# A two-layer hybrid block: where the RWKV decay products, the attention output norm and the key factor stand in the engines' order

### What does this kernel compute?

```python
def diff_attn_branch(q, k, v, lp, layer, pos, ctx_k, ctx_v):
    ...
    o = diff_attend(q, k_all, v_all, lam)                 # 4 heads x 64 values
    o = rmsnorm(o, lp['att_onorm_g']) * (1.0 - lam_init)
    return o.reshape(b, s, ATT_WIDTH), k, v

# rwkv_branch, for each direction d of two:
#   w = sigmoid(w0[d] + tanh(xw) @ w2[d])      decay = exp(-exp(-0.5) * w)
#   a = sigmoid(a0[d] + xa @ a2[d])
#   kk = k * kk_gain, normalised per head
#   kd = k * (1 + (a - 1) * ka)                (the key, with its key factor)
#   delta-rule scan over (r, decay, kd, v, kk, kk * a)
#   y = groupnorm(sum of directions) + bonus, times the gate
y = jnp.concatenate([y_ssd, y_rwkv, y_att], axis=-1) @ lp['w_out']
```

### Which lines change?

1. The three low-rank products of the first direction's decay ("lw0j"), with their Sigmoids, move ahead of the weighted values of unit 5. The other nine stay behind it, and VectorE copies the last values out between the decay sums of the first and of the second direction.
2. The attention's output norm leaves the place behind unit 5. Its squares now come after level 1 of the first RWKV step, its products and ScalarE's Ln and Exp after level 2, its last product on VectorE after level 3. The values are kept in the output tile meanwhile, the squares in a staging tile.
3. The key factor is computed as `a * ka + (1 - ka)` on ScalarE (six Identity activations of 128x384 a layer) and multiplied by the key on VectorE: two operations on 128x1152 for a direction where there were three. ScalarE's three products `k * ka` in unit 2 go.
4. Buffers of the two directions are exchanged so that nothing written early is still in use.

```diff
@@ job order
+        lora = lambda n, d: [(f"l{n}{d}{j}", "a") for j in range(NJ)]
+        if u == 2 * TT - 1:
+            jobs += lora("w", 0)
         jobs += [(f"wt{u // 2}{u % 2}{hh}", "a") for hh in range(2)] + [(f"pv{u // 2}{u % 2}", "v")]
-    jobs += [("on0", "a"), ("on1", "a")]
-    jobs += [(f"l{n}{d}{j}", "a") for n in "wa" for d in range(2) for j in range(NJ)] + ada(10) + ada(11)
+    jobs += lora("w", 1) + lora("a", 0) + lora("a", 1) + ada(10) + ada(11)
...
+            if lv == 2 and s == 0:
+                jobs += [("on0", "a"), ("on1", "a")]
@@ buffers
-        o_at = ar_a[:, 3072:3840].rearrange("p (j t) -> p j t", j=2)
-        sq_at = ar_a[:, 3840:5376].rearrange("p (c t) -> p c t", t=NT)
+        o_at = yv[:, 6:8, :]
+        on_at = stg[:, 0:768].rearrange("p (j t) -> p j t", j=2)
...
-        sig2, aa2 = (sig, three(y_t, 1)), (aa, vtok)
-        dd2, dx2, en2, ep2 = (dd, f_be[1]), (dx, f_al[1]), (en, f_rho[1]), (ep, f_ka[1])
+        sig2, aa2 = (three(y_t, 1), sig), (vtok, aa)
+        dd2, dx2, en2, ep2 = (f_be[1], dd), (f_al[1], dx), (f_rho[1], en), (f_ka[1], ep)
@@ TensorE
+                def low_rank(n, d):
+
+                    r = {"w": slice(0, 64), "a": slice(64, 128)}[n]
+                    lo = slot(LORA_SLOT)[:, 0:768].rearrange("p (d n) -> p d n", d=2)
+                    for j in range(NJ):
+                        b = claim(f"l{n}{d}{j}")
+                        full(mm(b[:, 0:NT], lo[r, d, P * j:P * j + P], xwa[r, :]))
+
...
+                    if u == 2 * TT - 1:
+                        arrived(LORA_SLOT)
+                        low_rank("w", 0)
                     weighted_values(u // 2, u % 2)
-                for j in range(2):
-                    pe.wait_ge(S["o_ready"], j + 1)
-                    b = claim(f"on{j}")
-                    full(mm(b[:, 0:NT], cc(C_B64), sq_at[:, j, :]))
...
+                low_rank("w", 1)
+                low_rank("a", 0)
+                low_rank("a", 1)
                 ada(10)
                 ada(11)
...
+                        if s == 0 and lv == 2:
+                            for j in range(2):
+                                pe.wait_ge(S["o_ready"], j + 1)
+                                b = claim(f"on{j}")
+                                full(mm(b[:, 0:NT], cc(C_B64), on_at[:, j, :]))
@@ VectorE
+                go(TS(one_ka, par[:, PAR["ka"]:PAR["ka"] + 3], -1.0, 1.0, ALU.mult, ALU.add), "one_ka_in")
...
-                values_out(2 * TT - 1)
-                v.wait_ge(S["emptied_v"], table["pv21"].count)
-                for j in range(2):
-                    go(TTT(sq_at[:, j, :], o_at[:, j, :], o_at[:, j, :], ALU.mult), "o_ready")
-                for j in range(2):
-                    v.wait_ge(S["on_rs"], j + 1)
-                    go(STT(out=yv[:, 6 + j, :], in0=o_at[:, j, :], scalar=lam[:, 5:6], in1=rs_at[:, j, :], op0=ALU.mult, op1=ALU.mult), "att_done")
-
-
-                v.wait_ge(S["kx_ready"], NJ)
...
-                    v.wait_ge(S["emptied_a"], table[f"la{d}{NJ - 1}"].count)
-                    go(STT(out=sig2[d][:, :, :], in0=aa2[d][:, :, :], scalar=-1.0, in1=kxa[:, :, :], op0=ALU.add, op1=ALU.mult), "v_chain")
+                    v.wait_ge(S["kf_ready"], 3 * d + 3)
+                    v.wait_ge(S["kkn_ready"], 1)
                     go(TTT(aa2[d][:, :, :], aa2[d][:, :, :], kkn[:, :, :], ALU.mult), "v_chain")
-                    v.wait_ge(S["v_chain"], cnt["v_chain"] - 1)
-                    go(TTT(sig2[d][:, :, :], sig2[d][:, :, :], kv, ALU.add), "v_chain")
+                    go(TTT(sig2[d][:, :, :], sig2[d][:, :, :], kv, ALU.mult), "v_chain")
...
                 decay_sums(0)
+                values_out(2 * TT - 1)
                 decay_sums(1)
...
+                        if s == 0 and lv == 1:
+                            for j in range(2):
+                                go(TTT(on_at[:, j, :], o_at[:, j, :], o_at[:, j, :], ALU.mult), "o_ready")
+                        if s == 0 and lv == 3:
+                            for j in range(2):
+                                v.wait_ge(S["on_rs"], j + 1)
+                                go(STT(out=o_at[:, j, :], in0=o_at[:, j, :], scalar=lam[:, 5:6], in1=on_at[:, j, :], op0=ALU.mult, op1=ALU.mult), "att_done")
@@ ScalarE
-                    if u == 2:
-                        for j in range(NJ):
-                            go(act(kxa[:, j, :], rkv[:, 3 + j, :], ACT.Copy, scale=col("ka", j)), "kx_ready")
...
+                    if u == 2 * TT - 1:
+                        low_rank("w", 0)
...
-                for j in range(2):
-                    b = filled(f"on{j}")
-                    do(act(rs_at[:, j, :], b[:, 0:NT], ACT.Ln, scale=1.0 / 64, bias=eps), "emptied_a")
-                    do(act(rs_at[:, j, :], rs_at[:, j, :], ACT.Exp, scale=-0.5), "on_rs")
-
-                a.wait_ge(S["att_done"], 2)
...
+                low_rank("w", 1)
+                a.wait_ge(S["kkn_ready"], 1)
+                low_rank("a", 0)
+                low_rank("a", 1)
                 exp_ln_tables()
...
                     if d == 0:
+                        a.wait_ge(S["bank_full"], table["pv21"].n + 1)
                         go(act(pr, mref2[0][:, 0:9], ACT.Exp, scale=-G), "decay_exp")
...
+                    a.wait_ge(S["emptied_a"], table[f"la{d}{NJ - 1}"].count)
+                    for j in range(NJ):
+                        go(act(sig2[d][:, j, :], aa2[d][:, j, :], ACT.Identity, scale=col("ka", j), bias=one_ka[:, j:j + 1]), "kf_ready")
                     ada_copy(10 + d)
...
+                        if s == 0 and lv == 2:
+                            for j in range(3):
+                                if j < 2:
+                                    b = filled(f"on{j}")
+                                    go(act(on_at[:, j, :], b[:, 0:NT], ACT.Ln, scale=1.0 / 64, bias=eps), "emptied_a")
+                                if j > 0:
+                                    a.wait_ge(S["emptied_a"], table[f"on{j - 1}"].count)
+                                    go(act(on_at[:, j - 1, :], on_at[:, j - 1, :], ACT.Exp, scale=-0.5), "on_rs")
```

More of the change, by code:

```diff
@@ L329, in build @@
         sig, aa, dd, dx, en, ep = (three(ar_a, k) for k in range(6))
-        kkn, kxa = three(h_t, 0), three(h_t, 1)
+        kkn = three(h_t, 0)
         unit = lambda a, k: a[:, 1536 * k:1536 * (k + 1)].rearrange("p (g i t) -> p g i t", g=4, i=3)
@@ L414, in build @@
         mref2 = sml[:, 268:277], sml[:, 330:339]
+        one_ka = sml[:, 340:343]
         pre = [sml[:, 277 + 9 * d:286 + 9 * d].rearrange("p (j t) -> p j t", j=3) for d in range(2)]
@@ L428, in build @@
                  "x2_ready h2_part h2_ready rt_pre rt_exp gate_ready out_free xin_in rwkv_st zx s_moe "
-                 "hc_ready hc2_ready kx_ready rho_ready lt_ready xt0_ready hhi_in hlo_in hi_in lo_in l2_masked m1_masked m2_masked ht_hi hot_ready pos_ready tab_ready pad_zero y_zero iota_in pick_first pick_ready gate_rows gp_ready stage_in hid_ready place_ready ys_hi tok_done sn_rs on_rs passed").split()
+                 "hc_ready hc2_ready kkn_ready one_ka_in kf_ready rho_ready lt_ready xt0_ready hhi_in hlo_in hi_in lo_in l2_masked m1_masked m2_masked ht_hi hot_ready pos_ready tab_ready pad_zero y_zero iota_in pick_first pick_ready gate_rows gp_ready stage_in hid_ready place_ready ys_hi tok_done sn_rs on_rs passed").split()
         S = {n: ctx.enter_context(nc.semaphore(n)) for n in names}
@@ L890, in _ @@
                             full(mm(b[:, 0:NT], cc(C_B64), sq_kk[:, j, :]))
+                    if u == 2 * TT - 1:
+                        arrived(LORA_SLOT)
+                        low_rank("w", 0)
                     weighted_values(u // 2, u % 2)
-                for j in range(2):
-                    pe.wait_ge(S["o_ready"], j + 1)
-                    b = claim(f"on{j}")
-                    full(mm(b[:, 0:NT], cc(C_B64), sq_at[:, j, :]))
[L898 to L901, removed]
-                        for j in range(NJ):
-                            b = claim(f"l{n}{d}{j}")
-                            full(mm(b[:, 0:NT], lo[r, d, P * j:P * j + P], xwa[r, :]))
+                low_rank("w", 1)
+                low_rank("a", 0)
+                low_rank("a", 1)
                 ada(10)
@@ L1482, in _ @@
                         v.wait_ge(S["kk_rs"], 1)
-                        go(TTT(kkn[:, :, :], kkn[:, :, :], rs_kk[:, :, :], ALU.mult), "v_chain")
-                values_out(2 * TT - 1)
-                v.wait_ge(S["emptied_v"], table["pv21"].count)
-                for j in range(2):
-                    go(TTT(sq_at[:, j, :], o_at[:, j, :], o_at[:, j, :], ALU.mult), "o_ready")
-                for j in range(2):
-                    v.wait_ge(S["on_rs"], j + 1)
-                    go(STT(out=yv[:, 6 + j, :], in0=o_at[:, j, :], scalar=lam[:, 5:6], in1=rs_at[:, j, :], op0=ALU.mult, op1=ALU.mult), "att_done")
-                v.wait_ge(S["kx_ready"], NJ)
```

(14 more changed lines are left out.)

### What did one profiled run look like?

The page is one execution under the profiler, slowest core; times in us unless marked ns, Lnnn a source line. Parts: engine busy times, 40 slices in busy tenths (PEclk is TensorE's granted clock), DMA queues, the critical chain, the costliest instruction groups (busy, mean ns, idle before and its releaser), DMA issues.

```text
span 1779.8 us, 29499 instructions
## 1 busy us (share of the span) xinstructions
PE 1594.5 (90%) x11803; PEld 1349.8 (76%) x11803; DVE 863.0 (48%) x1750; ACT 492.4 (28%) x932; POOL 26.3 (1%) x29
## 2 busy tenths in 40 slices
PE   4899897699999899989889998886999898999896
PEld 2499644399975599989847994446999648999896
DVE  1462565866671625322324428567676535441223
ACT  0333434433320221101104344462334112110102
POOL 0000000000000010000000000000000001000000
PEclk8999998899999899999999999988999998999998
DMA  9533342200000269999543343521000120999860
GB/s 292 167 96 107 119 153 85 95 2 2 6 18 17 95 192 293 297 260 294 179 132 107 107 133 104 166 72 48 2 6 2 35 95 24 292 298 294 261 203 36
DMA packets 199765, 230.52 MB, mean 130 GB/s; under 512 B 21060, under 2 KB 185288, under 8 KB 199496
## 3 DMA queue, kind: packets, MB, share of 16 engines
q1 hardware_dynamic: 179376, 219.90, 38.7%
q10 hardware_dynamic: 19176, 5.79, 1.6%
q0 software_dynamic: 1072, 2.88, 0.6%
HBM read 225.67 MB, written 2.88 MB: 128 GB/s over the span
## 4 chain that ended last, share of the span: by engine, by line
PE 79%; DVE 11%; issue 4%; ACT 4%; ACTq 2%; POOLq 0%; DVEq 0%; POOL 0%
PE ps L592 65%; PE ps L596 4%; PE ps L598 4%; PE ps L597 4%; ACT ar_a L1848 2%; PE ps L604 1%; DVE sml L1439 1%; DVE ar_a L1552 1%; ACT ar_b_r L1848 1%; DVE ar_a L1353 0%; ACT h_t L1848 0%; DVE h_t L1543 0%; DVE h_t L1558 0%; DVE ar_a L1555 0%; DVE ar_a L1357 0%
## 5 line engine op out<-in xcount | busy, mean ns | idle before, releaser
L592 PE MATMUL ps<-h_t,ring 128*128 128x128 f32 x2688 | 310.1, 277 | 5.0 <-ACT h_t L1848 5.0
L592 PEld LDWEIGHTS ps<-h_t,ring 128*128 128x128 f32 x2688 | 306.6, 194 | 5.4 <-issue 5.4
L592 PE MATMUL ps<-y_t,ring 128*128 128x128 f32 (+1 forms) x1600 | 247.7, 315 | 19.3 <-issue 12.7
L592 PEld LDWEIGHTS ps<-y_t,ring 128*128 128x128 f32 x1600 | 207.2, 196 | 56.7 <-issue 25.3
L1848 ACT ACTIVATE ar_a<-ps 128x384 f32<-128x384 f32 (+4 forms) x186 | 82.2, 485 | 553.9 <-PE ps L592 439.3
L592 PE MATMUL ps<-ring,scond 128*2 128x256 f32 x768 | 178.5, 391 | 29.1 <-POOLq L537 11.5
L592 PEld LDWEIGHTS ps<-ring,scond 128*2 128x2 f32 x768 | 64.4, 87 | 133.5 <-issue 34.5
L1784 DVE TENSOR_TENSOR ar_a<-ps,ar_a 128x256 f32<-128x256 f32 x42 | 17.8, 425 | 264.8 <-ACT ar_a L1848 264.7
L592 PE MATMUL ps<-h_t,ar_a 128*128 128x128 f32 x1152 | 138.4, 276 | 0.0
L592 PEld LDWEIGHTS ps<-h_t,ar_a 128*128 128x128 f32 x1152 | 133.1, 192 | 0.7
L598 PE MATMUL ps<-ar_a_r,ring_r 128*128 128x384 f32 x368 | 124.6, 339 | 0.0
(11 more groups left out here) (309 smaller groups left out, 2068.5 us busy)
## 6 DMA issues: line engine op xcount, KB each, us to landing
ring<-in_moe_w SPq DMA_DIRECT2D x126, 1024.0 KB, 5.6
ring<-in_ada_w SPq DMA_DIRECT2D x48, 1024.0 KB, 5.2
ring<-in_w_in SPq DMA_DIRECT2D x24, 1024.0 KB, 5.2
ring<-in_w_out SPq DMA_DIRECT2D x8, 1024.0 KB, 5.0
cst<-shape_constants ACTq DMA_DIRECT2D x1, 1991.0 KB, 9.3
out<-ar_a POOLq DMA_DIRECT2D x3, 512.0 KB, 3.0
ar_a<-in_x_sample SPq DMA_DIRECT2D x1, 1024.0 KB
ring<-in_w_in SPq DMA_DIRECT2D x2, 512.0 KB, 4.8
```

The source lines that it names most:

```text
L592: return pe.matmul(out, lhsT, rhs, start=start, stop=stop)
```

### What were the times without the change?

| | before |
|---|---|
| median of 3 executions | 1781.53 us (1780.85 to 1781.94) |
| profiled execution: time / span in the trace | 1781.67 / 1779.8 us |
| TensorE matmul busy | 1594.5 us, 90% of the span |
| VectorE busy | 863.0 us, 48% |
| ScalarE busy | 492.4 us, 28% |
| chain that ended last, by engine | TensorE 79%, VectorE 11%, ScalarE 4%, issue 4% |
| mean granted TensorE clock | 0.951 of full speed |

### Did it help?

New time over old: 0.9944, so faster.

| | before | after |
|---|---|---|
| median (range) of 20 executions | 1780.26 us (1777.73 to 1784.01) | 1771.51 us (1758.57 to 1779.88) |
| ratio, 95% interval | | 0.9944 (0.993 to 0.9958) |
| profiled execution: time / span | 1781.67 / 1779.8 us | 1775.37 / 1772.2 us |
| mean granted TensorE clock, profiled | 0.951 | 0.944 |

What follows compares the result with a forecast made beforehand. VectorE was taken to bound the kernel between the attention and the first RWKV matrix. The terms 7.8 + 1.4 - 1.6 - 0.5 gave 7.1 us a layer, 14.2 us for both, hence 1767.5 us, range 1762 to 1774 us.

Steps and rivals of the forecast that it cites:

- The earlier sums: VectorE's scans between attention and first RWKV matrix: start at about 307.4 us instead of 314.69, 7.3 us earlier.
- the sum: All priced gains less costs: 7.1 us a layer, 14.2 us for both layers, hence 1767.5 us.
- 7.8 us a layer between the attention and the RWKV matrix: VectorE's stretch before the first RWKV matrix: 9.6 us saved, less 1.8 us waiting for ScalarE, gives 7.8 us.
- the wait for the key factors: VectorE before the RWKV matrix: waits for ScalarE's first key factor, 1.8 us taken off the gain.
- VectorE's own operations: Before the RWKV matrix: one operation of about 1.3 us a direction goes, 2.6 us; a 0.3 us copy comes in.
- the first low-rank product: TensorE, ahead of the last transposes: enters at about 303.9 us and takes half a microsecond before the scans.
- The table load of 1.28 us: ScalarE, between the first low-rank product and the scans: 1.28 us counted on the way to the scans.
- The three products with ka in unit 2: ScalarE in attention unit 2: they lie on the chain and go, saving 1.4 us of 1.51 us.
- The cost given back in the first RWKV step: RWKV step: norm's two products bare on TensorE, 1.56 us; 0.5 us charged for VectorE's squares and last products.
- The strongest way to a slower kernel: RWKV levels: engines wait, Ln/Exp table load, early Sigmoids delay values; over 9 us a layer, about 1786 us; slower 0.02.

### Why was the prediction right, and where its sum was off?

**The outcome.** The kernel became 0.56% faster (ratio 0.9944, 0.993 to 0.9958), about 10 us, because the path to the first RWKV matrix became shorter: in the profiled execution it starts 4.7 us earlier in layer one (337.73 instead of 342.46 us), for VectorE's decay sums start 8.5 us earlier (306.18 instead of 314.69 us) and part of that is lost again in new waits. The earlier sums are what the prediction built on. It forecast 14.2 us; the time lay in its range, the sum was some 40% too large.

**The main cause.** The largest piece of the earlier start is the attention's output norm leaving the chain of waits ahead of the sums. With TensorE's waits filled with spare products, so that the clock hardly enters, the scans start 11.7 us behind the values of unit 4 in the kernel before, 6.6 us with the norm's move alone, and 4.1 us with the whole change: 5.1 us by the norm, 2.5 by the early decay products. In total time the norm's move alone, filled waits in both versions, took the kernel from 1776.0 to 1772.8 us (ratios 0.9975 and 0.9942), since 1.9 us a layer go back in the RWKV step. The whole change took it to 1759.4 us (0.9856). So the norm's move is the main cause of the earlier sums, but in total time the runs show it for only 3 to 6 us of the 17 to 21 that the whole change is worth with filled waits. The early decay products and the key factor on ScalarE mostly stand in for each other on the stretch up to the RWKV matrix: it takes 39.5 us before, 34.3 us with the norm's move and 32.7 us with both, and with the early products undone alone 32.8 us. With either undone alone the kernel took 1766.8 and 1770.9 us, neither slower than the change itself. The key factor's part has 1.5 us a layer besides, the products with ka that go. By the trace that makes some 3.1 us a layer for these two parts together (1.6 and 1.5 us), about as for the norm's move (5.1 less 1.9). Another 1.5 us a layer is the clock, which fell at unit 2 in the version with the norm's move alone (10.5 us from the values of unit 2 to those of unit 3) and did not in the other (9.0). That accounts for some 9 of the 12.8 us between the two profiled spans; the rest lies behind the RWKV matrix and was not traced.

**The step that was off: 7.8 us a layer between the attention and the RWKV matrix.** Counted from the values of unit 4 to the RWKV matrix of the second direction handled, the kernel before took 40.5 us and the changed one 38.4, a gain of 2.1 (2.9 in layer two). Of the 5.7 us that are missing, 1.4 lie ahead of the first scans (5.9 us earlier behind the values of unit 4, not 7.3), 1.8 in a wait ahead of the second scans, which the sum put at nothing, and 2.5 in the wait for the key factors (4.26 us, not 1.8). VectorE's own operations came out as priced. Behind these are two causes.

First, the clock. The sum gave the first low-rank product half a microsecond and the rest of the way to the scans what it took before, at full clock. In the changed kernel TensorE's granted clock stood at 0.50 (1.2 GHz) from 292 to past 314 us, and the three products took 4.21 us, on the path to the Sigmoids. The table load of 1.28 us, which the sum had on this path, was out of it: ScalarE did it from 299.58 to 300.86 us, ahead of the first product's start (301.25), and the scans still gained 1.4 us less than forecast. With three spare products in each of two waits the clock held at 1.00, they took 2.20 us, the stretch fell to 32.7 us, and the kernel took 1759.4 us. The stretch is then 7.8 us shorter than in the kernel before, the figure predicted, but the match is partly luck: 1.0 us of it the same filling saves in the kernel before too, the wait for the key factors was still above the forecast, and the scans started 8.6 us earlier behind the values of unit 4, not 7.3. The same filling in the kernel before was worth 0.25% only, against 0.9% here: in the changed kernel the low-rank products lie on the path, and the clock was low there.

Second, ScalarE's queue. The prediction saw that VectorE would wait for the first key factors and allowed 1.8 us. It was 4.26 us. At full clock the wait ahead of the second scans went and the one for the key factors was still 3.15 us, so most of the latter is ScalarE's order: exponentials of 3.25 us and then three activations of 1.89 us. With the key factors ahead of the exponentials the wait was 0.36 us in layer one and 0.98 in layer two, and the kernel took 1764.0 us (0.9891), although the early low-rank products again ran at half clock. Layer two, where the clock was as low as in the changed kernel, gives 2.8 us a layer for the order alone.

**What held.** The three products with ka in unit 2 were priced at 1.4 us; the values of unit 2 start 1.7 us earlier, 0.2 of which the two profiles already had between them, so 1.5. What the prediction left out is that the clock then held there: 1.2 us more in layer one (9.07 instead of 10.30 us from the values of unit 2 to those of unit 3) and 1.6 in layer two (9.07 instead of 10.63). That the total came within the range is in part luck: this gain, which the sum had not counted, makes up for some of what the stretch lacks. The cost given back in the first RWKV step was priced at 2.1 us; from the RWKV matrix to the long run of products behind the levels the kernel before took 45.45 us (342.46 to 387.91) and the changed one 47.47 (337.73 to 385.20), 2.0 us. Of these, 1.7 us lie inside the levels that take in the norm, 0.3 us ahead of them. The strongest way to a slower kernel, a table load for Ln and Exp inside the levels and engines waiting in turn, did not come: no table load stands there in the timeline.

**The clock goes with the spread.** The kernel before varied from 1777.7 to 1784.0 us, the changed one from 1758.6 to 1779.9 over 20 executions, and its time follows the mean granted clock: 1758.57 us at 0.958, 1779.88 us at 0.944 (a line through the 20 gives 1.27 us for 0.001 of clock, correlation -0.93). The fastest execution of the changed kernel is as fast as the four with filled waits (1755.2 to 1760.1 us), and its slowest is no faster than the median before, 1780.3 us. Seen so, much of the gain comes to an execution only when the clock holds.

**What stays open.** Why the clock stays down so long in the changed kernel was not isolated. The fall comes right after a wait of 2.33 us, but the kernel before has waits of 2 to 3.4 us at the same places and its clock came back sooner. In the version with the key factors first it came back at about 306 us in layer one and stayed low through the same products in layer two. Nor was it tried which of the two filled waits matters, or the norm's move alone without filling, or filled waits together with the key factors first, which treat the two causes apart.

### What carries over to other kernels?

When work is moved ahead, price it at the clock that the engine will have in its new place, and at both levels where the stretch before it has waits. A wait that a change shortens can be worth more than its length, if the clock used to fall behind it (here 1.5 us of wait and 1.2 to 1.6 us of clock). Then walk each engine's queue in order, not only the one that bounds the stretch: here VectorE was freed and ScalarE's order became the bound. Two parts of a change that shorten the same path are worth less together than the sum of each; undoing one at a time shows it, and a held clock makes such comparisons readable.

### What did the runs show of the hardware?

TensorE's clock fell behind waits that are short. The eight profiles have two layers each. In the eight layers in which ScalarE has the three products with ka, TensorE waited 2.0 us ahead of the values of unit 2, and in seven of them its clock fell to 0.50 right behind, so that the way to the values of unit 3 took 10.3 to 10.6 us (9.0 where it held). In the eight without these products the wait was 0.5 us, the clock held every time, and the same way took 9.0 to 9.1 us.

TensorE's clock did not come back through work alone for a long time. From 299.3 to 314 us of the changed kernel TensorE was busy for 14.64 of 14.70 us and the clock stayed at 0.50. A part of it:

```profile
299.30:306.20 6.90, 6.88 (x22) 4.27 (x23) 1.99 (x6) 3.28 (x5) 0.00 (x0) 0.50 0.01 2
```

Most of that work were products over 64 of the 128 rows (the low-rank ones) and into 64 columns (the values). In the version with filled waits the same products kept the full clock that they found. That the cause is the rows or columns was not tested. The Trainium skill, page "TensorE: Matmul & The Clock Gate", Part 1 (The HAM clock gate), says that the default state of the clock is the throttled one and that activity releases it. The filled waits agree with that (clock 1.00 from 282 to 312 us); the stretch above shows that a TensorE which the profile calls 100% busy can stay at the lower level all the same.

Filling a wait with spare matmuls cost nothing that the trace shows: from the values of unit 3 to those of unit 4 it took 6.26 us with the spare products, and 6.25 us in the version without early decay products, where those of unit 3 also ran at full clock. It took 12 us off the changed kernel by the medians (1771.5 to 1759.4 us), 0.9% by the ratios: more than the change itself.
